# Sixteen tokens of the dense part scored by gathered rows, queries of tokens 128-255 first, two table pieces loaded ahead

## The chip, the cores and the metric

The kernel runs on one core of a Trainium2 chip. The metric is the device time of one execution in microseconds (us). A core has TensorE (PE, with its weight loads PEld), VectorE (DVE), ScalarE (ACT), GpSimd (POOL) and SyncE (SP), which here only issues DMA transfers; 16 DMA engines serve the queues of SP, ACT and POOL. Everything is in fp32, and the trace holds two instructions for each matmul of the program.

## What is computed

The program computes two blocks on 256 tokens of width 1024. The first (attention, a long convolution and a gated feed-forward) is not touched. The second has two layers, each with a mixing part and then this sparse expert layer over two tables of 16,384 rows, `u_tab` and `v_tab`, 64 MB each:

```python
def peer_ffn(xn, wq, sub_keys, u_tab, v_tab):
    q = jnp.matmul(xt, wq).reshape(t, PEER_HEADS, 2, PEER_SUBDIM)
    scores = jnp.einsum('thcd,hcnd->thcn', q, sub_keys)
    sv, si = lax.top_k(scores, PEER_TOPK)
    ...
    idx = jnp.take_along_axis(cand_i, best_p, axis=-1)
    gate = jax.nn.softmax(best_s, axis=-1)
    ...
        act = jnp.einsum('td,thkd->thk', xb, u_tab[ib])
        wgt = jax.nn.gelu(act) * gb
        return jnp.einsum('thk,thkd->td', wgt, v_tab[ib])
```

Each token has 8 heads of 16 chosen experts, so 128 of the 16,384.

## The kernel before

**Two ways to an expert.** Tokens 0 to 151 (`TS` = 152) are scored densely: TensorE multiplies every row of the first table with them, in 32 pieces of 2 MB; a piece gives two *pairs* (pairs of tiles of 128 experts), numbered 0 to 63, `expert_scores`. Tokens 160 to 255 (96, `ROW_TOKENS`) go by gathered rows: one indirect DMA on POOL fetches 128 table rows (128 x 1024 floats, called a *row* here), one for each partition, which stands for 16 tokens x 8 heads and one of the 16 ranks. Tokens 152 to 159 (`MIXED` = 8) are scored by rows (8 tokens x 16 parts, so 8 rows), but weighted densely. So a layer gathers `SROWS` = 8 + 96 = 104 rows of the first table. The second table is then used densely for 160 tokens (`TD`, `expert_values`), with 96 gathered rows for the others.

**Order of a layer's second half.** TensorE computes the queries (`peer_wq_2`, four loads of 2 MB; jobs `pq0` to `pq7`, each two times 128 channels by 256 tokens), and between them the scores against the keys (`sc` jobs, tokens 128-255 and 0-127 in turns). ScalarE copies both out. VectorE then searches (`choose`): four times for tokens 128-255, each with a search over keys and one over candidates. From these it makes the row numbers: TensorE forms a product behind pair 5 (`row_indices`, `IDX_AFTER`), VectorE picks (`pick_indices`), and POOL starts to gather. VectorE goes on with the four searches for tokens 0-127, then the softmax (its exponential on ScalarE behind pair 20) and `gate_ready`.

**Rows.** The ring `GR` has eight slots. The tokens of a row are spread over partitions by ScalarE and TensorE (`replicate`, `spread_rows`). The first 12 rows (`POOL_ROWS`) are multiplied on POOL and summed on ScalarE (`row_product`, `row_sum`); POOL may multiply two rows for each mark `searching` that VectorE sets at the start of a search in the last three choosings. The other rows are dots on VectorE (`row_dots`): six before the gates begin, then 9 for every 4 pairs. A gather waits until its slot was used.

**Gates.** Behind pair 22 TensorE transposes the choice (`selections`), behind pair 24 it forms a small product for the mixed tokens (`mixed_weights`). From then on each pair has one or two batches of four tokens: VectorE makes one-hot rows (`onehots`, line 2290), ScalarE scales them (line 1490), TensorE multiplies them (`gate_tiles`), and VectorE multiplies the result into the activations and does its row dots. All engines run their own lists in order.

**Loads.** SP streams everything through three slots of 2 MB (`stream`): a load waits until the load three places earlier was used up. In the weighting three rows are freed with each piece (`v_used`).

Of the kernel before, what the change touches and what calls it, by code (L numbers as in the profile page):

```python
# [25 lines left out]
P = 128  # L26
D = 1024
# [38 lines left out]
MIXED = GTOK // 2  # L66
MTOPK = TOPK // 2
MSLOTS = NSEL // MTOPK
# [3 lines left out]
SROWS = MTOPK + ROWS  # L72
# [40 lines left out]
def pairs_before(n):  # L113
# [11 lines left out]
COUNTS.update(sbk_ready=3, columns_in=16, layer_params_in=16, keys_in=16, l_squared=8, l_added=6, l_normed=4, x_weighted=KC, z_weighted=KC, mq_scaled=6, column_ready=2, l_inverse=2, sb_exp=3,  # L125
              idx_ready=4, idx_picked=1, chooser=2, replicated=SGROUPS, row_product=POOL_ROWS, row_summed=POOL_ROWS, searching=POOL_ROWS // 2, v_used=XQ - 1, row_acts=SGROUPS, mixed_acts=1, mixed_set=1,
# [66 lines left out]
def build(nc, ins, out):  # L193
    ctx = ExitStack()
    with ctx:
# [86 lines left out]
        def view(start, *shape):  # L282
# [56 lines left out]
        GR = [SQF[:, n * D:(n + 1) * D] for n in range(4)] + [take(D) for _ in range(RING - 4)]  # L339
        XNG = take(2, D)  # L340
        oh_at = a_at[0]
        OH = take(4, BATCH, P)
        SELT = take(3, T)
        YP = [view(oh_at, D), view(oh_at + D, D), XNG[:, 0, :], XNG[:, 1, :]]
# [14 lines left out]
            "columns_in", "layer_params_in", "keys_in", "gate_in", "sb_wexp", "y2_done", "l_squared", "l_added", "l_rooted",  # L359
# [30 lines left out]
        loads, first_tile = [], []  # L390
# [42 lines left out]
        def _(pe):  # L433
# [396 lines left out]
            for layer in range(LAYERS):  # L830
# [163 lines left out]
                def sub_scores(t, b):  # L994
                    jobs.wait_read(pe, f"pq{2 * t + 1}")
# [7 lines left out]
                for t in range(4):  # L1003
                    if t == 1:
                        inverse_columns(2)
                    tile, w = layer_weights("peer_wq_2", t * WSIZE, WSIZE)
                    w = w.rearrange("p (k n) -> p k n", k=KC)
                    for j in range(2):
                        if j == 1:
                            used_up.append(tile)  # L1010
                        channel_job(f"pq{2 * t + j}", w, XG, [j * 256, j * 256 + P],
                                    ready=(s("x_weighted"), since("x_weighted")) if t == 0 and j == 0 else None)
                        if t == 0 and j == 0:
                            added_sums("ls2", 2)
                        if t:
                            sub_scores(t - 1, 1 - j)
                sub_scores(3, 1)
                sub_scores(3, 0)
                pe.wait_ge(s("l_normed"), since("l_normed") + 4)

                def expert_scores(q):

                    tile, w = weights(lambda layer: ins["peer_ut_2"][bass.ds(layer * (XQ * P) + q * P, P), :], WSIZE)
                    w = w.rearrange("p (k n) -> p k n", k=KC)
                    for a in range(2):
                        if a == 1:
                            used_up.append(tile)
# [1735 lines left out]
```

## Time and profile before

| | us |
|---|---|
| median of the runs | 2137.96 (2134.68 to 2140.6, three runs) |
| the profiled execution | 2138.88 |
| its span | 2137.1 |
| PE busy / PEld busy | 2090.6 / 1879.6 |
| DVE / ACT / POOL busy | 1272.1 / 483.1 / 573.4 |

Of the chain of work that ended last, TensorE has 66%, DMA 16% and VectorE 14%. Over the span the core read 614.62 MB. Busy TensorE is not TensorE at its best, as matmuls overlap; a stage is read by what its engines wait for and by the rate of the DMA engines. Times in the rows are us from the start of the span. The first layer's expert part runs from about 640 to 1310, the second's from about 1460 to 2130.

### The profile page before, as it was taken

What the parts mean: (1) busy time and instruction counts of PE and PEld (TensorE: products, weight loads), DVE (VectorE), ACT (ScalarE), POOL (GpSimd) and SP (SyncE); (2) the same over time, 40 slices, a digit from 0 to 9 for tenths busy, and PEclk for the clock granted to TensorE, in tenths of its full rate; (3) what the DMA queues carried; (4) which work ended last, traced back from release to release, by engine and by line L of the source; (5) the groups of instructions that cost most, each with busy time, mean ns of one, the idle gap of its engine ahead of it and who ended that gap; (6) DMA issues with size and microseconds to landing.
All of it is one profiled execution on the core that took longest, in us unless ns stands there. A gap on an engine that the chain in (4) does not pass through costs nothing.

```text
span 2137.1 us, 32229 instructions
## 1 busy us (share of the span) xinstructions
PE 2090.6 (98%) x13230; PEld 1879.6 (88%) x13230; DVE 1272.1 (60%) x2592; ACT 483.1 (23%) x1116; POOL 573.4 (27%) x452
## 2 busy tenths in 40 slices
PE   9998999999999999999999999999999999999999
PEld 6476788887678999999999998578999999999998
DVE  3876312125546897899444445654898889644444
ACT  3115300002431244443000002241224543100000
POOL 0000000000000175565333331000066655433332
PEclk9999999999999999999999999999999999999999
DMA  9641334344333699999999996324499999999997
GB/s 385 259 165 40 138 118 161 135 160 175 138 119 138 236 395 391 416 416 414 409 409 406 409 402 254 150 99 157 159 369 380 415 417 418 408 409 409 406 409 274
DMA packets 115565, 617.88 MB, mean 289 GB/s; under 512 B 10457, under 2 KB 11993, under 8 KB 96986
## 3 DMA queue, kind: packets, MB, share of 16 engines
q1 hardware_dynamic: 57402, 403.78, 47.9%
q0 software_dynamic: 57728, 209.94, 25.0%
q8 instruction: 105, 1.72, 0.3%
q10 hardware_dynamic: 288, 2.10, 0.3%
q14 instruction: 42, 0.34, 0.0%
HBM read 614.62 MB, written 1.15 MB: 288 GB/s over the span
## 4 chain that ended last, share of the span: by engine, by line
PE 66%; DMA 16%; DVE 14%; issue 2%; ACT 2%; SPq 0%; DVEq 0%; ACTq 0%
PE psum L465 64%; DMA arena<-in_peer_v 11%; DMA arena<-in_peer_u,small 4%; DVE arena L2281 3%; DVE arena L2290 2%; PE psum L525 1%; DVE arena L2218 1%; DVE arena L2216 1%; DVE arena L2308 1%; DVE arena L2245 1%; ACT arena L1490 1%; DMA arena<-in_w_mod 1%; DVE arena L2221 1%; DVE arena L2253 0%; DVE arena L2259 0%
## 5 line engine op out<-in xcount | busy, mean ns | idle before, releaser
L465 PE MATMUL psum<-arena 128*128 128x160 f32 (+5 forms) x6390 | 980.0, 315 | 22.0 <-DMA arena<-in_peer_v 10.8
L465 PEld LDWEIGHTS psum<-arena 128*128 128x128 f32 (+1 forms) x6390 | 900.8, 190 | 83.1 <-issue 27.6
L465 PE MATMUL psum<-HT,arena 128*128 128x152 f32 (+1 forms) x5472 | 844.6, 314 | 3.7 <-ACT HT L1311 3.2
L465 PEld LDWEIGHTS psum<-HT,arena 128*128 128x128 f32 x5472 | 793.6, 190 | 41.2 <-issue 5.7
L2333 DVE SCALAR_TENSOR_TENSOR arena<-arena,small 128x1024 f32<-128x1024 f32 x180 | 231.3, 1285 | 298.7 <-DMA arena<-in_peer_v,small 298.7
L2496 POOL DMA_INDIRECT arena<-in_peer_u,small x208 | 273.3, 1314 | 238.5 <-DVE small L2281 145.2
L2496 POOL DMA_INDIRECT arena<-in_peer_v,small x192 | 215.3, 1122 | 359.4 <-PE psum L465 238.7
L2281 DVE CUSTOM_DVE_ANT_0 arena<-arena 128x1024 f32<-128x1024 f32 x184 | 218.4, 1221 | 23.0 <-DMA arena<-in_peer_u,small 22.8
L2507 POOL TENSOR_TENSOR arena<-arena 128x512 f32<-128x512 f32 x12 | 15.5, 1289 | 725.9 <-ACT arena L1343 725.6
L465 PE MATMUL psum<-arena,HT 128*128 128x384 f32 (+3 forms) x544 | 193.1, 511 | 0.5 <-DVE HT L1951 0.5
L465 PEld LDWEIGHTS psum<-arena,HT 128*128 128x128 f32 x544 | 102.8, 191 | 81.3 <-issue 32.5
L1147 ACT ACTIVATE arena<-psum 128x512 f32<-128x512 f32 (+3 forms) x106 | 54.9, 548 | 470.1 <-PE psum L525 310.7
L1490 ACT ACTIVATE arena<-arena 128x128 f32<-128x128 f32 x320 | 102.1, 390 | 196.2 <-DVE arena L2290 196.2
L1928 DVE TENSOR_SCALAR arena<-psum,arena 128x256 f32<-128x256 f32 x22 | 12.0, 544 | 161.9 <-PE psum L465 161.5
L2290 DVE TENSOR_TENSOR arena<-arena,KON 128x1024 f32<-128x1024 f32 x80 | 97.4, 1220 | 3.6 <-ACT arena L1147 3.6
L1343 ACT ACTIVATE arena<-XT 128x512 f32<-128x512 f32 x16 | 10.1, 630 | 344.1 <-DVE XT L2443 291.5
L2308 DVE TENSOR_TENSOR arena<-psum,arena 128x200 f32<-128x200 f32 (+18 forms) x76 | 61.6, 811 | 29.7 <-ACT arena L1497 29.6
L2216 DVE MAX8 arena<-arena 128x8 f32<-128x128 f32 (+1 forms) x192 | 51.7, 325 | 24.4 <-ACT arena L1447 22.2
L1478 ACT ACTIVATE arena<-psum 128x304 f32<-128x304 f32 (+17 forms) x120 | 40.8, 340 | 109.9 <-PE psum L465 109.9
L525 PEld LDWEIGHTS psum<-KON,arena 128*128 128x128 f32 x400 | 45.2, 141 | 21.5 <-DVE arena L1827 9.0
L525 PE MATMUL psum<-KON,arena 128*128 128x128 f32 x400 | 54.5, 275 | 9.0 <-DVE arena L1827 4.3
L2526 POOL TENSOR_TENSOR arena<-arena 128x1024 f32<-128x1024 f32 x24 | 56.7, 2367 | 22.4 <-DVEq L2208 22.2
(261 smaller groups left out, 1128.9 us busy)
## 6 DMA issues: line engine op xcount, KB each, us to landing
arena<-in_peer_ut SPq DMA_DIRECT2D x64, 2048.0 KB, 10.6
arena<-in_peer_v SPq DMA_DIRECT2D x64, 2048.0 KB, 18.1
arena<-in_w_in SPq DMA_DIRECT2D x16, 1536.0 KB, 6.3
arena<-in_w_up SPq DMA_DIRECT2D x11, 2048.0 KB, 7.4
arena<-in_peer_wq SPq DMA_DIRECT2D x8, 2048.0 KB, 7.2
arena<-in_w_mod SPq DMA_DIRECT2D x6, 2048.0 KB, 13.9
arena<-in_w_out SPq DMA_DIRECT2D x6, 2048.0 KB, 7.3
arena<-in_w_down SPq DMA_DIRECT2D x11, 1024.0 KB, 4.9
```

Of the source, the lines that this page charges most:

```text
L465: return pe.matmul(o, a, b, start=start, stop=stop, skip_group_check=True)
L525: last = pe.transpose(ps[0:rows, j * P:(j + 1) * P], part, IDENT)
L1147: act.activation(dst, src, ACT.Copy).then_inc(psum_free[jobs.where[name][0]], 1)
L1478: last = act.activation(WA[:, 2 * m:2 * m + 2, done:TS], ps[:, :, done:TS], ACT.Gelu_apprx_tanh)
L1490: last = act.activation(rows, rows, ACT.Copy, scale=SELT[:, 2, at:at + 1])
L2216: done[n] = steps.later(dve.max(out=v, in_=values))
L2281: dve.tensor_tensor_reduce(out=GR[j], in0=GR[j], in1=XNG[:, g % 2, :], scale=1.0, scalar=0.0, op0=ALU.mult, op1=ALU.add, accum_out=ACTV[:, ...
L2290: dve.tensor_tensor(OH[:, 2 * (n % 2):2 * (n % 2) + 2, :, :], bc(SELT[:, 0:2, at:at + BATCH].unsqueeze(3), P, 2, BATCH, P), bc(IOTA.unsque ...
L2308: dve.tensor_tensor(w, ps[:, :].rearrange("p (x i) -> p x i", x=BATCH)[:, :, 0:2 * m], w, ALU.mult).then_inc(free(f"g{n}"), 1)
L2333: dve.scalar_tensor_tensor(y, GR[j], w, y, ALU.mult, ALU.add).then_inc(s("rows_used"), 1)
L2496: pool.indirect_dma_start(out=GR[j], out_offset=None, in_=rows, in_offset=bass.IndirectOffsetOnAxis(ap=EG[:, n:n + 1].bitcast(U32), axis=0 ...
L2526: pool.tensor_tensor(GR[j], GR[j], XNG[:, group_of(n) % 2, :], ALU.mult).then_inc(s("row_product"), 1)
```

## The change

Sixteen tokens (144 to 159) instead of eight are scored by rows: `TS` is 144, and `SROWS` is 112. The queries are formed for 128 tokens at a time, first all four loads for tokens 128-255, then for tokens 0-127; since three slots hold the four loads, the first load is fetched again for the last job. The keys' scores of a job stand in the middle of the next job. The row numbers are formed behind pair 1 instead of pair 5, in one reduction. Two pieces of the first table (`UA`) are loaded outside the ring, behind the second query load, into the place of ring slots 4 to 7 and of the spread tokens; so the first spread stands behind pair 4 now, and slots 4 to 7 are filled behind pair 1. POOL multiplies 16 rows instead of 12, with marks in all four choosings of tokens 0-127; ScalarE sums five rows in four pairs from pair 6. VectorE does 8 dots before the gates (rows 16 to 23) and then 88 instead of 86.

```diff
-MIXED = GTOK // 2
+MIXED = GTOK
-SROWS = MTOPK + ROWS
+SROWS = SGROUPS * TOPK
-POOL_ROWS, SUM_LAG = 12, 9
-DOTS_BEFORE, DOTS_NUM, DOTS_DEN = 18, 9, 4
+POOL_ROWS, FIRST_SUM = 16, 6
+DOTS_BEFORE, DOTS_NUM, DOTS_DEN = 24, 9, 4
+AHEAD = 2
+QUERY_ORDER = [(1, 0), (1, 1), (1, 2), (1, 3), (0, 1), (0, 2), (0, 3), (0, 0)]
...
-        IDX_AFTER = 5
-        SPREAD_AFTER = [0, 1, 20, 28, 35, 42, 49]
-        IX_SPLIT = [(0, 1), (1, 4), (4, SGROUPS)]
+        IDX_AFTER = 1
+        SPREAD_AFTER = [4, 5, 21, 30, 37, 44, 51]
+        IX_SPLIT = [(0, 4), (4, SGROUPS)]
...
+        UA = [view(ahead_at + n * WSIZE, WSIZE) for n in range(AHEAD)]
...
+                def queries_of(n):
+                    b, t = QUERY_ORDER[n]
+                    if n < 4 or t not in query_tiles:
+                        query_tiles[t] = query_tile(t)
+                    tile, w = query_tiles[t]
+                    ps = begin(f"pq{b}{t}")
+                    for j in range(4):
+                        for k in range(KC):
...
+                            last = mm(ps[:, j * P:(j + 1) * P], w[:, k, j * P:(j + 1) * P],
+                                      XG[:, k, b * P:(b + 1) * P], k == 0, k == KC - 1)
+                        if j == 1 and n:
+                            if n == 1:
+                                inverse_columns(2)
+                            sub_scores(*QUERY_ORDER[n - 1])
+                    if n == 0 or n >= 4:
+                        used_up.append(tile)
...
-                    tile, w = weights(lambda layer: ins["peer_ut_2"][bass.ds(layer * (XQ * P) + q * P, P), :], WSIZE)
+                    if q < AHEAD:
+                        pe.wait_ge(s(f"ahead_in{q}"), since(f"ahead_in{q}") + 16)
+                        w = UA[q]
+                    else:
+                        tile, w = weights(lambda layer: ins["peer_ut_2"][bass.ds(layer * (XQ * P) + q * P, P), :], WSIZE)
...
-                    if 0 <= m - SUM_LAG < POOL_ROWS:
-                        row_sum(m - SUM_LAG)
+                    for n in range(POOL_ROWS):
+                        if m == FIRST_SUM + n * 4 // 5:
+                            row_sum(n)
...
-                          searching=(b, t) in ((0, 1), (0, 2), (0, 3)))
+                          searching=b == 0)
...
-                gathers("peer_u_2", 0, RING)
+                gathers("peer_u_2", 0, 2)
+                jobs.wait_read(pool, f"sc{QUERY_ORDER[7][0]}{QUERY_ORDER[7][1]}")
+                pool.sem_inc(tick, 1)
+                gathers("peer_u_2", 2, 2)
+                jobs.wait_full(pool, f"u{2 * AHEAD - 3}")
+                pool.sem_inc(tick, 1)
+                gathers("peer_u_2", 4, RING - 4)
...
+                    if n == first_query[layer] + 1:
+                        for q in range(AHEAD):
+                            at = (layer * XQ + q) * P
+                            load(UA[q], ins["peer_ut_2"][at:at + P, :], f"ahead_in{q}")
```

Line numbers of the changed kernel differ from those before (matmuls stand at 456 and 516 instead of 465 and 525, gathers at 2501 instead of 2496). On TensorE the rows from the last score jobs of a layer to the middle of the scoring were, before (128x128 from `arena` alone are scores or row numbers, with `KON` the spread tokens):

```order
L465 MATMUL psum<-arena 128x256 x16
L465 MATMUL psum<-arena 128x128 x12
L465 MATMUL psum<-HT,arena 128x152 x16
L525 MATMUL psum<-KON,arena 128x128 x8
L465 MATMUL psum<-HT,arena 128x152 x16
L525 MATMUL psum<-KON,arena 128x128 x8
L465 MATMUL psum<-HT,arena 128x152 x64
L465 MATMUL psum<-arena 128x128 x7
L465 MATMUL psum<-HT,arena 128x152 x240
```

and in the changed kernel, from the queries (all 128x128 now, with the scores among them) on:

```order
L456 MATMUL psum<-arena 128x128 x32
L456 MATMUL psum<-arena,KON 128x256 x2
L456 MATMUL psum<-arena 128x128 x16
L516 MATMUL psum<-KON,rstd 128x128 x2
L456 MATMUL psum<-arena 128x128 x240
L456 MATMUL psum<-HT,arena 128x144 x32
L456 MATMUL psum<-arena 128x128 x7
L456 MATMUL psum<-HT,arena 128x144 x48
L516 MATMUL psum<-KON,arena 128x128 x8
L456 MATMUL psum<-HT,arena 128x144 x16
L516 MATMUL psum<-KON,arena 128x128 x8
L456 MATMUL psum<-HT,arena 128x144 x256
```

The product of the row numbers (x7) moved from behind 96 table matmuls to behind 32, ahead of the two spreads that it stood behind. On POOL the rows from the last products (`TENSOR_TENSOR`) to the weighting's gathers were, before:

```order
L2526 TENSOR_TENSOR arena<-arena 128x1024
L2496 DMA arena<-in_peer_u,small 128x1024 x3
L2474 DMA bounce<-arena 96x128
L2496 DMA arena<-in_peer_u,small 128x1024 x6
L2480 DMA small<-bounce 128x6x16
L2496 DMA arena<-in_peer_u,small 128x1024 x78
L2496 DMA arena<-in_peer_v,small 128x1024 x96
```

and are now, four products and four gathers later:

```order
L2529 TENSOR_TENSOR arena<-arena 128x1024
L2501 DMA arena<-in_peer_u,small 128x1024 x3
L2479 DMA bounce<-arena 96x128
L2501 DMA arena<-in_peer_u,small 128x1024 x6
L2485 DMA small<-bounce 128x6x16
L2501 DMA arena<-in_peer_u,small 128x1024 x82
L2501 DMA arena<-in_peer_v,small 128x1024 x96
```

Behind the transfer of the gates (`small<-bounce`) stand 82 gathers instead of 78. SP's queue in one layer was

```order
L2563 DMA arena<-in_w_in 128x3072 x4
L2563 DMA arena<-in_w_out 128x4096 x2
L2563 DMA arena<-in_peer_wq 128x4096 x4
L2563 DMA arena<-in_peer_ut 128x4096 x32
L2563 DMA arena<-in_peer_v 128x4x1024 x32
```

and is now

```order
L2568 DMA arena<-in_w_in 128x3072 x4
L2568 DMA arena<-in_w_out 128x4096 x2
L2568 DMA arena<-in_peer_wq 128x4096 x2
L2559 DMA arena<-in_peer_ut 128x4096 x2
L2568 DMA arena<-in_peer_wq 128x4096 x3
L2568 DMA arena<-in_peer_ut 128x4096 x30
L2568 DMA arena<-in_peer_v 128x4x1024 x32
```

Two table pieces stand between the second and third query load, and there is a fifth query load.

## Rows read from the trace of the kernel before

**Rows 1.** Stretches of the first layer: each engine's busy time, clock, DMA share and rate

```profile
core 0: us, PE busy (x) PEld busy (x) DVE busy (x) ACT busy (x) POOL busy (x), PEclk, DMA share, GB/s
638.00:702.00 64.00, 63.88 (x329) 57.15 (x329) 42.26 (x182) 10.58 (x19) 1.27 (x1) 1.00 0.39 140
702.00:733.00 31.00, 31.00 (x247) 31.00 (x246) 23.19 (x85) 8.52 (x14) 1.10 (x2) 1.00 0.62 227
733.00:813.00 80.00, 77.51 (x601) 77.06 (x600) 74.78 (x259) 29.71 (x60) 57.39 (x39) 1.00 0.97 379
813.00:852.00 39.00, 39.00 (x314) 39.00 (x314) 31.72 (x55) 20.62 (x58) 21.77 (x17) 1.00 0.99 395
852.00:1017.00 165.00, 162.38 (x1289) 161.58 (x1288) 146.97 (x229) 68.81 (x219) 96.80 (x70) 1.00 1.02 416
1017.00:1310.00 293.00, 287.23 (x2099) 283.90 (x2097) 135.24 (x133) 1.16 (x7) 101.95 (x90) 1.00 1.01 400
```

**Rows 2.** Waits, in total, times, longest: PE and DVE 813 to 1021, PE later

```profile
PE psum L465 <- ACT arena L1490: 2.6, 3, 1.5
PE psum L465 <- DVE arena L2364: 1.4, 1, 1.4
...
DVE arena L2281 <- DMA arena<-in_peer_u,small: 12.4, 13, 2.8
...
PE psum L465 <- DMA arena<-in_peer_v: 5.4, 7, 1.0
```

**Rows 3.** PE in order of time: start, us, instructions merged, idle before

```profile
638.12 7.14 PE L465 MATMUL psum<-arena 128*128 128x256 f32 x32 [0.98 <-DVE XT L2187]
...
701.74 4.30 PE L465 MATMUL psum<-HT,arena 128*128 128x152 f32 x32
...
728.29 1.72 PE L465 MATMUL psum<-arena 128*128 128x128 f32 x14
729.86 62.17 PE L465 MATMUL psum<-HT,arena 128*128 128x152 f32 x480
791.86 1.04 PE L525 MATMUL psum<-KON,arena 128*128 128x128 f32 x8
...
802.27 0.88 PE L525 MATMUL psum<-KON,arena 128*128 128x128 f32 x6 [1.11 <-DVE arena L2390]
...
812.80 0.39 PE L465 MATMUL psum<-KON,arena 128*128 128x8 f32 x2 [1.38 <-DVE arena L2364]
...
819.04 1.05 PE L465 MATMUL psum<-arena 128*128 128x128 f32 x8
819.94 4.30 PE L465 MATMUL psum<-HT,arena 128*128 128x152 f32 x32
```

**Rows 4.** Line 2563, the stream's DMA issues on SP, 612 to 640

```profile
L2563 SPq DMA_DIRECT2D arena<-in_peer_wq x2: 327/328/328, 630.3 to 637.2; - x2
```

**Rows 5.** DVE, choosing: in order of time, and two of the chain

```profile
661.87 0.88 DVE L2216 MAX8 arena<-arena 128x8 f32<-128x128 f32 x4 [8.42 <-ACT arena L1447]
...
675.87 0.24 DVE L2270 TENSOR_SCALAR arena<-arena,base 128x32 f32<-128x32 f32 x1
...
776.72 1.29 DVE arena L2253 x2
...
794.51 1.29 DVE arena L2253 x2
```

**Rows 6.** POOL: three gathers in order of time, and the row products' group

```profile
733.70 1.12 POOL L2496 DMA_INDIRECT arena<-in_peer_u,small  x1 [29.91 <-DVE small L2359]
...
812.20 0.94 POOL L2496 DMA_INDIRECT arena<-in_peer_u,small  x1 [0.31 <-issue]
...
821.66 1.71 POOL L2496 DMA_INDIRECT arena<-in_peer_u,small  x1 [7.62 <-DVE small L2281]
...
L2526 POOL TENSOR_TENSOR arena<-arena 128x1024 f32<-128x1024 f32 x24 | 56.7, 2367 | 22.4 <-DVEq L2208 22.2
```

**Rows 7.** ACT: copies of queries and scores, groups with count, busy us, mean ns

```profile
L1147 ACT ACTIVATE arena<-psum 128x512 f32<-128x512 f32 x84 | 47.4, 596 | 454.2 <-PE psum L525 310.7 <-PE psum L465 143.5
L1447 ACT ACTIVATE arena<-psum,small 128x512 f32<-128x512 f32 x16 | 11.0, 688 | 4.6 <-PE psum L465 4.6
```

More of the change, by code:

```diff
@@ L389, in build @@
         block = ctx.enter_context(nc.Block())
-        loads, first_tile = [], []
+        loads, first_tile, first_query = [], [], []
         ITEMS = [("A", b, h) for b in range(TB) for h in (0, 2, 1, 3)] + \
@@ L1001, in sub_scores, with query_tile @@
                     end(last, name)
-                for t in range(4):
-                    if t == 1:
-                        inverse_columns(2)
+                first_query.append(len(loads))
+                query_tiles = {}
+                def query_tile(t):
                     tile, w = layer_weights("peer_wq_2", t * WSIZE, WSIZE)
[L1007 to L1016, printed above, removed]
@@ L1017, in _ @@
-                sub_scores(3, 1)
-                sub_scores(3, 0)
+                    return tile, w.rearrange("p (k n) -> p k n", k=KC)
+                def queries_of(n):
[6 more added lines that the diff above has]
+                        for k in range(KC):
+                            if n == 0 and j == 0:
+                                pe.wait_ge(s("x_weighted"), since("x_weighted") + k + 1)
+                            last = mm(ps[:, j * P:(j + 1) * P], w[:, k, j * P:(j + 1) * P],
[6 more added lines that the diff above has]
+                        used_up.append(tile)
+                        del query_tiles[t]
+                    end(last, f"pq{b}{t}")
@@ L2351, in pick_indices @@
                             ).then_inc(free(f"ix{half}"), 1)
-                    for part in range(len(IX_SPLIT)):
-                        jobs.wait_read(dve, f"ix{part}")
-                    steps.later(dve.tensor_reduce(ACTV[:, 0:MTOPK], PICK[:, 0:NSEL].rearrange(
-                        "p (j k) -> p k j", k=MTOPK), AX.X, ALU.add))
-                    steps(dve.tensor_reduce(ACTV[:, MTOPK:SROWS].rearrange("p (g k) -> p g k", k=TOPK),
-                                            PICK[:, NSEL:SGROUPS * NSEL].rearrange("p (g h k) -> p g k h", h=PH, k=TOPK),
-                                            AX.X, ALU.add))
+                    for half in range(2):
+                        jobs.wait_read(dve, f"ix{half}")
+                    steps(dve.tensor_reduce(ACTV.rearrange("p (g k) -> p g k", k=TOPK),
+                                            PICK.rearrange("p (g h k) -> p g k h", h=PH, k=TOPK), AX.X, ALU.add))
                     dve.tensor_copy(EG.bitcast(U32), ACTV).then_inc(s("idx_picked"), 1)
@@ L2532, in _ @@
                 for n in range(POOL_ROWS):
-                    if n == MTOPK:
-                        for half in range(2):
-                            jobs.wait_read(pool, f"xn1{half}")
-                        pool.sem_inc(tick, 1)
                     row_product(n)
```

115 lines of the change are left out of this document (52 added, 63 removed).

## The prediction

> **What bounds the kernel now.** I read the table of stretches first. TensorE's clock is granted at its upper level, 2.4 GHz, in every stretch, so no edit here can win or lose by it. In a layer the scoring by the first table runs from 702 to 1017 us and the weighting by the second from 1017 to 1310 [rows 1]. TensorE is busy in nearly all of it, but so are the DMA engines: their share is 0.97 from 733, 1.02 from 852 to 1017, and 1.01 to the end, at 416 and 400 GB/s. Before 733 they are free: 140 and 227 GB/s. The second layer repeats this with spans that differ by about 1 us, so I sum one layer and double it.
>
> Then the waits. From 813 to 1017 TensorE stands 2.6 us for one-hot rows and 1.4 us for a small product, while VectorE stands 12.4 us for gathered rows; after 1017 TensorE waits 5.4 us for table pieces [rows 2]. The weighting takes as long as its bytes: 32 pieces of 128 x 4096 floats (2.097 MB) and 96 rows of 128 x 1024 (0.524 MB) make 117.4 MB, over 400 GB/s 293.5 us, which is the stretch. So from about 850 to 1300 both TensorE and DMA are near full, and the DMA sets the end.
>
> **Dense columns.** A pair of expert tiles is 32 instructions [rows 3]. At 152 columns 480 of them take 729.86 to 791.86, 0.129 us each, 4.13 a pair; at 128 columns eight take 819.04 to 819.94, 0.1125 each. For 144 columns the line between the two gives 0.1236 and a price by columns alone 0.1224; I take 0.123, 3.94 a pair, 0.20 us less. Over 64 pairs that is 12.7 us of TensorE a layer (11.5 to 14).
>
> **Queries.** Now eight jobs of 32 instructions with 256 columns; then eight of 64 with 128 columns, at 0.1125 us 7.2 each. With eight score jobs of eight instructions (0.9 each) and the sums between (1.1) they take 65.9 us from 638.12, so 704.0; the last score job then waits for ScalarE's copy of the last queries, about 1 us (0 to 2), since no job stands between. The table starts at 705.0 instead of 701.74 [rows 3]: 3.3 us later. The fifth query load adds 2.1 MB, in a stretch at 140 GB/s: nothing. The two pieces ahead stand in SP's queue between the second and third query load, which were issued at 630.3 and 637.2 [rows 4]. Four loads, 8.4 MB, take 21 us at 400 GB/s from 630.3, so they are through at about 652; the third query load is needed at 654.5. So 0 us, and without that cover a few (rival three).
>
> **Row numbers earlier.** The first search began at 661.87, and was done 14.2 us later [rows 5]. The scores of tokens 128-255 now come out of half the columns: the first are there after two jobs, the middle product and ScalarE's two copies of 0.6 and 0.7 us [rows 7], at about 655.8, and the next always before VectorE is done. Four searches end at about 712.6. TensorE reaches the product of the numbers after its second pair, 705.0 + 7.9 = 712.9, instead of 728.29 [rows 3]. From there to the first gather it was 5.4 us (733.70, [rows 6]), so gathers start at 718.3, 15.4 us sooner.
>
> **Sixteen row products.** With them on GpSimd (2.37 us each [rows 6]) a search lasts 17.8 us, 776.72 to 794.51, against 14.2 alone [rows 5]: 0.9 us for each of four products. Sixteen give VectorE 3.6 us more, and since each product frees a slot, 24 rows are issued by about 790. The Trainium skill, page SBUF — State Buffer, section SBUF: two separate sides, says that a GpSimd operation and a VectorE operation with two SBUF inputs exclude each other for a whole instruction; by it four more products would cost up to their full 9.5 us, while the trace shows 0.9 each. Either way the cover is large: VectorE's choosing starts about 15 us sooner, and ScalarE's exponential stands behind pair 20, at about 792, in any case. The four more sums on ScalarE, from pair 6, come at about the pace of the products (five in four pairs of 3.9 us); a wait of a few us is covered by the four PSUM banks that hold a pair each. The four more row dots on VectorE fall in its waits.
>
> **Where the gates begin.** The small product after pair 24 (812.80) starts the gated part [rows 3]. From 701.74 it took 111.06 us. Off: 25 x 0.20 = 5.0, and the wait of 1.11 us at 802.27, since VectorE is done sooner. The wait of 1.38 stays: it is a chain from pair 23 over ScalarE's copy, the one-hots and the activations. So 705.0 + 111.06 - 6.1 = 810.0: **2.8 us sooner** (0 to 5).
>
> **The gated part is paid in bytes.** At its start 26 rows were issued (8 + 12 + 6, the last at 812.20; the next waits until 821.66 [rows 6]), so 78 of 104 were to come. Now 8 + 16 + 8 = 32 are issued, of 112: 80 to come. Two more rows are 1.05 MB, at 416 GB/s **2.5 us**. From 813 to 852 the DMA ran at 395 GB/s; faster pairs ask sooner, and if it then ran at 416, that is 39 x 21 GB/s = 0.82 MB, 2.0 us. I take **1.5 us off** (0 to 2). TensorE's 39 x 0.20 = 7.8 us in this part go into waits for one-hots: a pair asks for one piece's half and 2.25 rows, 2.23 MB, which is 5.4 us of DMA against 5.02 before and 4.8 after. So what was gained on TensorE stands behind VectorE's dots, which stand behind rows. The weighting has the same bytes as before: 0.
>
> **Sum.** -2.8 + 2.5 - 1.5 = -1.8 us a layer, -3.6 in all. The profiled execution took 2138.88 us, its span 2137.1; so 2135.3, **2135**. The median of the runs is 2137.96 (2134.68 to 2140.6), 0.9 below the profiled one. About 0.3%, 6.4 us, is what a measurement of this kernel can tell from no change. With the bounds of the terms (-5 to 0, 2.5, -2 to 0, and up to 1 more from other waits) a layer lies between -4.5 and +3.5; the forecast's own range is 2130 to 2146.
>
> **Rivals.**
> One: *TensorE sets the pace, and the rows fit.* Then a layer gains 12.7 + 1.1 - 3.3 = 10.5 us, in all 21: 2118. For it speaks that TensorE stood only 4 us in the gated part, that VectorE's 12.4 us of waits are shorter than the part gained elsewhere, and that gathers start 15.4 us sooner. Against it: 416 GB/s and 1.02 for 165 us, and a weighting stage exactly as long as its bytes. With half of it, 2128.
>
> Two: *the eight rows are not ahead when the gates begin, slower.* The place is GpSimd's queue: each of rows 8 to 21 is issued only behind a product, and a product only behind a mark of VectorE's search, two a mark. If 26 rows are issued at that point instead of 32, 86 are to come: eight more than before, 10.0 us at 1.26 each; less 2.8 and 1.5 that is +5.7 a layer, 2150; if the gates begin no sooner either, 2156. It decides at about 30 rows: below that the change loses. The Trainium skill, page Perfetto Trace Analysis, section Identifying the Most-Contended Engine, tells to optimize first what is occupied most; by that rule an edit that relieves TensorE at the cost of the DMA should lose, and here the trace puts the DMA at 1.02.
>
> Three: *the pieces ahead do not come free.* If the third query load lands late behind them, the table starts later by that much: 5 us late makes -2.8 into +2.2 and the layer +3.2, 2145. The trace is against it, but by some 2 us of room only.
>
> **How the numbers follow.** The forecast 0.45 (of it faster 0.11, within 0.3% 0.32, slower 0.02), rival one 0.27 (faster), two 0.16 (slower), three 0.12 (within 0.08, slower 0.04). So faster 0.38, within 0.40, slower 0.22. The range goes from 2119, which leaves out the fastest part of rival one, to 2147, which leaves out most of rival two.
>
> **What would show it.** In the changed profile: the 144-column instructions at 0.123 us; the first table matmul near 705; the first gather near 718; the small product after pair 24 near 810 with 32 rows issued; DMA at 416 GB/s from about 845 and more TensorE waits for one-hots than 2.6 us; the weighting again 293 us. If the scoring stage ends 8 us or more sooner and the DMA rate is above 416, rival one holds; if fewer than 30 rows are out at 810, rival two; a TensorE wait for a query load is rival three. I am wrong if the DMA had room that the shares do not show.

## The result, and the profile after

| | us |
|---|---|
| the changed kernel, median of ten runs | 2147.18 (2142.35 to 2156.83) |
| the kernel before, ten runs beside it | 2137.52 (2134.68 to 2140.60) |
| ratio | 1.0047, 95% interval 1.0035 to 1.0060 |
| the profiled execution after, its span | 2144.65, 2142.8 |

The change made the kernel slower, by about 10 us by the medians. The forecast was 2135, and the range ended at 2147.0, just under the median. The two profiled executions differ by less, 5.8 us. The changed one reached the queries of the first layer 2.07 us sooner (636.05 against 638.12, [rows 3]); the change does not touch the first block, and over the traces of all runs this start lies between 634.5 and 645.0. From the start of the queries to the end of the weighting its layers took 676.8 and 674.6 us, those before 672.5 and 671.5: 4.3 and 3.2 us more. Times after are compared from the start of the queries on.

First what the page says of bytes; before, 614.62 MB were read. Then the stretches of the first layer, with the columns of [rows 1]:

```profile
HBM read 627.20 MB, written 1.15 MB: 293 GB/s over the span
```

```profile
636.00:656.00 20.00, 19.95 (x175) 19.88 (x176) 7.48 (x25) 2.63 (x6) 2.20 (x2) 1.00 0.91 388
656.00:676.00 20.00, 20.00 (x182) 20.00 (x181) 19.69 (x92) 2.35 (x4) 0.00 (x0) 1.00 0.00 1
676.00:702.00 26.00, 25.31 (x227) 25.12 (x226) 25.52 (x115) 4.69 (x8) 0.00 (x0) 1.00 0.68 249
702.00:736.00 34.00, 33.98 (x281) 33.77 (x281) 31.88 (x125) 10.79 (x19) 16.79 (x12) 1.00 0.64 242
736.00:808.00 72.00, 69.78 (x572) 69.56 (x570) 67.51 (x171) 28.82 (x60) 57.80 (x38) 1.00 0.97 387
808.00:826.00 18.00, 16.29 (x115) 16.29 (x116) 11.11 (x20) 8.70 (x27) 6.87 (x5) 0.81 0.92 351
826.00:851.00 25.00, 25.00 (x211) 25.00 (x210) 22.01 (x38) 13.62 (x38) 15.73 (x12) 1.00 1.00 394
851.00:1017.00 166.00, 158.64 (x1283) 157.56 (x1282) 144.57 (x229) 68.81 (x217) 95.16 (x71) 0.98 1.01 413
1017.00:1313.00 296.00, 286.52 (x2097) 283.70 (x2097) 137.25 (x137) 1.76 (x8) 104.05 (x91) 1.00 1.00 399
```

12.58 MB more are read, 6.29 a layer: eight rows (4.19) and a query load (2.10). The DMA engines do not move them faster: 413 and 399 GB/s where [rows 1] have 416 and 400. What is new is a stretch at 351 GB/s and a clock of 0.81 behind the gates' start. And the DMA stands still for 20 us in the queries, since all three slots and both places ahead are full by then.

TensorE in order of time (start, us, instructions, idle before):

```profile
636.05 7.38 PE L456 MATMUL psum<-arena 128*128 128x128 f32 x64 [0.98 <-DVE XT L2197]
...
702.48 8.01 PE L456 MATMUL psum<-HT,arena 128*128 128x144 f32 x64
710.50 1.83 PE L456 MATMUL psum<-arena 128*128 128x128 f32 x14
...
729.60 62.89 PE L456 MATMUL psum<-HT,arena 128*128 128x144 f32 x512
...
809.71 0.61 PE L456 MATMUL psum<-KON,arena 128*128 128x16 f32 x2 [3.93 <-DVE arena L2369]
810.16 3.76 PE L456 MATMUL psum<-arena 128*128 128x128 f32 x16
```

The small product comes 173.66 us after the queries' start (174.68 before), behind a wait of 3.93 us where [rows 3] have 1.38. VectorE shows why, ahead of it in order of time:

```profile
802.48 1.23 DVE L2292 CUSTOM_DVE_ANT_0 arena<-arena 128x1024 f32<-128x1024 f32 x1 [2.41 <-DMA arena<-in_peer_u,small]
...
804.38 1.23 DVE L2292 CUSTOM_DVE_ANT_0 arena<-arena 128x1024 f32<-128x1024 f32 x1 [0.66 <-DMA arena<-in_peer_u,small]
...
805.53 2.35 DVE L2301 TENSOR_TENSOR arena<-arena,KON 128x1024 f32<-128x1024 f32 x2
809.36 0.29 DVE L2369 TENSOR_TENSOR arena<-small,KON 128x128 f32<-128x128 f32 x1 [1.48 <-ACT small L1479]
```

The last two of the eight dots stand for rows 22 and 23, and the one-hots, ScalarE's scaling and the small product's input stand behind them. GpSimd's gathers in order of time (the first of the layer, rows 22, 23 and 31, then the first and eighth of the second table):

```profile
715.90 1.12 POOL L2501 DMA_INDIRECT arena<-in_peer_u,small  x1 [61.14 <-DVE small L2364]
...
788.75 1.15 POOL L2501 DMA_INDIRECT arena<-in_peer_u,small  x1 [0.30 <-ACT arena L1534]
790.20 0.93 POOL L2501 DMA_INDIRECT arena<-in_peer_u,small  x1 [0.31 <-issue]
...
809.03 0.94 POOL L2501 DMA_INDIRECT arena<-in_peer_u,small  x1 [0.30 <-issue]
...
1008.16 1.10 POOL L2501 DMA_INDIRECT arena<-in_peer_v,small  x1 [0.30 <-issue]
...
1023.87 0.94 POOL L2501 DMA_INDIRECT arena<-in_peer_v,small  x1 [1.76 <-DVE small L2292]
```

Row 22 was asked for at 788.75, and VectorE could start on it at 802.48, 13.7 us later. The waits from the gates to the end of the layer (total, times, longest; VectorE and TensorE from 800 to 1021, then TensorE from 1017 to 1313):

```profile
DVE arena L2292 <- DMA arena<-in_peer_u,small: 22.8, 19, 3.3
...
PE psum L456 <- ACT arena L1501: 7.4, 3, 4.0
...
PE psum L456 <- DMA arena<-in_peer_v: 9.0, 10, 1.6
```

Against [rows 2] VectorE waits 10.4 us more for rows, TensorE 4.8 more for one-hots and 3.6 more for table pieces.

Stage lengths from TensorE in order of time (first / second layer), of every kernel below; the last column is TensorE's granted clock from 5 us ahead of the small product to the weighting:

| | queries | table to small product | to the weighting | weighting | layer | clock |
|---|---|---|---|---|---|---|
| before | 63.6 / 63.6 | 111.1 / 110.9 | 204.3 / 203.7 | 293.4 / 293.2 | 672.5 / 671.5 | 1.00 / 1.00 |
| after | 66.4 / 66.4 | 107.2 / 107.2 | 207.1 / 203.0 | 296.0 / 298.0 | 676.8 / 674.6 | 0.97 / 0.97 |
| e1 | 66.4 / 66.4 | 106.9 / 107.9 | 196.1 / 195.4 | 296.5 / 296.8 | 665.9 / 666.5 | 0.99 / 0.98 |
| e2 | 66.4 / 66.4 | 104.9 / 104.9 | 206.6 / 208.1 | 298.5 / 299.1 | 676.5 / 678.5 | 0.98 / 0.98 |
| e3 | 66.4 / 66.4 | 108.0 / 107.0 | 204.5 / 202.6 | 297.3 / 297.7 | 676.2 / 673.6 | 0.99 / 0.98 |
| e4 | 66.4 / 66.4 | 109.7 / 109.7 | 203.2 / 204.1 | 286.6 / 286.3 | 665.9 / 666.6 | 1.00 / 1.00 |
| e5 | 63.6 / 63.6 | 111.1 / 111.7 | 203.4 / 206.6 | 294.0 / 294.1 | 672.2 / 676.0 | 0.99 / 0.98 |
| e6 | 63.6 / 63.6 | 111.1 / 110.9 | 200.8 / 200.8 | 290.1 / 291.4 | 665.6 / 666.7 | 1.00 / 1.00 |
| e7 | 66.4 / 66.4 | 106.9 / 107.8 | 195.1 / 195.6 | 293.1 / 294.6 | 661.6 / 664.4 | 0.98 / 0.98 |
| e8 | 66.4 / 66.4 | 106.0 / 107.0 | 205.7 / 206.1 | 297.0 / 296.9 | 675.1 / 676.3 | 0.98 / 0.98 |
| e9 | 66.4 / 66.4 | 106.5 / 108.0 | 204.1 / 206.7 | 288.2 / 287.4 | 665.3 / 668.5 | 0.98 / 0.97 |
| e10 | 66.4 / 66.4 | 125.4 / 125.0 | 203.0 / 203.4 | 286.4 / 286.5 | 681.2 / 681.4 | 1.00 / 1.00 |
| e11 | 66.4 / 66.4 | 109.7 / 109.7 | 203.6 / 203.5 | 286.4 / 286.2 | 666.1 / 665.8 | 1.00 / 1.00 |
| e12 | 63.6 / 63.6 | 109.7 / 109.7 | 204.2 / 203.7 | 293.3 / 293.1 | 670.9 / 670.1 | 1.00 / 1.00 |
| e13 | 66.4 / 66.4 | 106.0 / 107.9 | 216.7 / 219.7 | 286.2 / 287.9 | 675.2 / 681.9 | 0.98 / 0.97 |
| e14 | 66.4 / 66.4 | 105.9 / 106.9 | 206.7 / 205.4 | 286.7 / 286.7 | 665.7 / 665.4 | 0.98 / 0.98 |

### The profile page after: what moved, and what is told of

It is laid out like the page before. It is cut to its first block, busy times and chain, and to the rows that moved or that the text cites. A ratio compares the mean times of both kernels' runs of the same rounds, so it can differ in the third digit from the quotient of the medians.

```text
span 2142.8 us, 33317 instructions
## 1 busy us (share of the span) xinstructions
PE 2079.4 (97%) x13742; PEld 1882.1 (88%) x13742; DVE 1297.0 (61%) x2600; ACT 488.5 (23%) x1128; POOL 608.5 (28%) x474
## 4 chain that ended last, share of the span: by engine, by line
PE 70%; DMA 16%; DVE 9%; issue 2%; ACT 1%; POOL 1%; SPq 0%; DVEq 0%; ACTq 0%; POOLq 0%
PE psum L456 68%; DMA arena<-in_peer_v 8%; DMA arena<-in_peer_u,small 7%; PE psum L516 1%; DVE arena L2229 1%; DVE arena L2227 1%; DVE arena L2292 1%; DVE arena L2270 1%; POOL arena L2529 1%; DVE arena L2301 1%; DMA arena<-in_w_mod 1%; DVE arena L2264 1%; DVE arena L2256 1%; DVE arena L2232 1%; ACT arena L1501 0%
## 5 line engine op out<-in xcount | busy, mean ns | idle before, releaser
L456 PE MATMUL psum<-arena 128*128 128x160 f32 (+6 forms) x6902 | 990.6, 305 | 38.1 <-DMA arena<-in_peer_v 18.6
L456 PEld LDWEIGHTS psum<-arena 128*128 128x128 f32 (+2 forms) x6902 | 923.2, 191 | 87.5 <-issue 27.6
L456 PE MATMUL psum<-HT,arena 128*128 128x144 f32 (+1 forms) x5472 | 822.5, 311 | 3.7 <-ACT HT L1325 3.2
L456 PEld LDWEIGHTS psum<-HT,arena 128*128 128x128 f32 x5472 | 773.1, 191 | 41.2 <-issue 5.7
L2501 POOL DMA_INDIRECT arena<-in_peer_u,small x224 | 293.5, 1310 | 310.9 <-DVE small L2292 150.7
L2501 POOL DMA_INDIRECT arena<-in_peer_v,small x192 | 210.2, 1095 | 366.2 <-PE psum L456 224.5
L2292 DVE CUSTOM_DVE_ANT_0 arena<-arena 128x1024 f32<-128x1024 f32 x192 | 228.7, 1220 | 48.3 <-DMA arena<-in_peer_u,small 48.1
L2512 POOL TENSOR_TENSOR arena<-arena 128x512 f32<-128x512 f32 x12 | 15.5, 1289 | 724.9 <-ACT arena L1357 724.6
L1357 ACT ACTIVATE arena<-XT 128x512 f32<-128x512 f32 x16 | 10.1, 630 | 343.1 <-DVE XT L2448 290.4
L2529 POOL TENSOR_TENSOR arena<-arena 128x1024 f32<-128x1024 f32 x32 | 77.1, 2415 | 10.5 <-DVEq L2219 9.1
L2319 DVE TENSOR_TENSOR arena<-psum,arena 128x200 f32<-128x200 f32 (+17 forms) x72 | 56.7, 787 | 23.2 <-ACT arena L1508 23.1
L2229 DVE FIND_INDEX8 arena<-arena 128x8 uint32<-128x128 f32 (+1 forms) x192 | 60.1, 329 | 0.0
```

Of the source, the lines that this page charges most:

```text
L456: return pe.matmul(o, a, b, start=start, stop=stop, skip_group_check=True)
L2229: done[n] = steps.later(dve.max_index(out=iout[:, r * 8:(r + 1) * 8].bitcast(U32), in_max=v, in_values=values))
L2292: dve.tensor_tensor_reduce(out=GR[j], in0=GR[j], in1=XNG[:, g % 2, :], scale=1.0, scalar=0.0, op0=ALU.mult, op1=ALU.add, accum_out=ACTV[:, ...
L2319: dve.tensor_tensor(w, ps[:, :].rearrange("p (x i) -> p x i", x=BATCH)[:, :, 0:2 * m], w, ALU.mult).then_inc(free(f"g{n}"), 1)
L2501: pool.indirect_dma_start(out=GR[j], out_offset=None, in_=rows, in_offset=bass.IndirectOffsetOnAxis(ap=EG[:, n:n + 1].bitcast(U32), axis=0 ...
L2529: pool.tensor_tensor(GR[j], GR[j], XNG[:, 0, :], ALU.mult).then_inc(s("row_product"), 1)
```

## The experiments

Each kernel was timed beside the kernel before on the same chip, whose medians were 2137.78 (e1 to e4), 2138.74 (e5 to e8), 2138.62 (e9 to e12) and 2136.90 (e13, e14). A ratio of 0.0010 is 2.1 us. My theory after the result (A) was that bytes set a layer's length; its rival (B) that TensorE does, through the late small product and the lower clock (C). Two more came up on the way: D, that rows which start early keep a lead that the weighting uses up; E, that the order in which VectorE's dots are written makes the rows late, not the bytes.

**Bytes or TensorE in the changed kernel: e1, e4.** e1 takes bytes out and leaves all instructions:

```diff
+part = 64 if m in range(34, 112, 10) else D
 pool.indirect_dma_start(
-    out=GR[j], out_offset=None, in_=rows, ...
+    out=GR[j][:, 0:part], out_offset=None, in_=ins[table].rearrange("l e (a d) -> (l e a) d", d=part), ...
```

> The changed kernel (2147 us), but of the 112 gathers of the first table in a layer eight (rows 34, 44, ... 104, all in the gated part) fetch 64 numbers a partition instead of 1024, so that 3.9 MB a layer are not read; their tokens' scores are left out. Instructions and waits stay. Theory A, bytes: the changed kernel moves 6.3 MB more a layer, had 5.6 of them done by 78 us after the queries' start and lost some 1.2 MB of lead later; the 1.8 MB left over at 0.408 MB/us are the 4.4 us that a layer is longer. Then this run gives back at least 4.4 us a layer and at most 3.9/0.408 = 9.6: between 2128 and 2138. Theory B, TensorE: the late small product (3.9 us) and the lower clock behind it make the layer longer, and bytes are hidden: 2145 to 2147.

Measured: 2130.56 us, ratio 0.9958 (0.9943 to 0.9973). e4 undoes the token part alone:

```diff
-MIXED = GTOK
+MIXED = GTOK // 2
...
-SROWS = SGROUPS * TOPK
+SROWS = MTOPK + ROWS
...
```

> The changed kernel with the token part undone: eight tokens by rows and 152 columns, as before the change; the order of the queries, the early row numbers, the two pieces ahead and the sixteen products stay. 4.2 MB a layer less than the changed kernel. Theory A, bytes: against the kernel before (2137.5) it needs only the fifth query load more, 2.1 MB, which it has done by the table's start along with 3.5 MB ahead; a layer is up to 5.9 us shorter than before, if TensorE allows: 2126 to 2132. Theory B, TensorE: the queries cost 2.8 us a layer, nothing else is won: 2141 to 2143.

Measured: 2126.70 us, ratio 0.9957 (0.9943 to 0.9972). Both went as A said, and B fell. From 1.0047 to 0.9958 and 0.9957 are 19.0 and 19.2 us, 9.5 and 9.6 a layer, for 3.93 and 4.19 MB: 0.41 and 0.44 MB/us, the rate at which the DMA engines run there (413 and 399 GB/s); the intervals leave some 2 us a layer either way. That e4 gives TensorE its 152 columns back and spares VectorE eight dots, and e1 does neither, makes no difference to the layer (666 us both). e4 is faster than both kernels. All bytes that these runs take out are those of gathered rows; that a byte of a streamed piece costs the same is argued from the full DMA, not shown. (The 5.6 MB in e1's expectation were done by 100 us after the queries' start; 78 is where that slice begins.)

**The same two cuts in the kernel before: e5, e6.**

```diff
-last = mm(ps[:, x * TS:(x + 1) * TS], w[:, k, c:c + P], HT[:, k, 0:TS],
+last = mm(ps[:, x * TS:x * TS + 144], w[:, k, c:c + P], HT[:, k, 0:144],
```

> The kernel before (2137.5 us) with 144 columns in the dense scoring instead of 152 (tokens 144 to 151 are left out of it, nothing takes their place): TensorE saves 0.19 us a pair, 12 us a layer, and no byte changes. Theory A, bytes: DMA sets the end of a layer, so the time stays: 2135 to 2138. Theory B, TensorE sets the pace: 10 us a layer less, 2117.

Measured: 2141.58 us, ratio 1.0009 (0.9997 to 1.0021). No gain. The waits of TensorE in e5, from 700 us to the weighting and in it:

```profile
PE psum L525 <- ACT arena L1510: 5.3, 3, 3.9
PE psum L525 <- DVE arena L2390: 4.3, 1, 4.3
PE psum L465 <- ACT arena L1490: 2.5, 3, 2.0
PE psum L465 <- DVE arena L2364: 1.6, 1, 1.6
...
PE psum L465 <- DMA arena<-in_peer_v: 6.6, 9, 1.0
```

They are 20.3 us against 10.5 in [rows 2] and [rows 3]: 9.8 of the 12 us saved stand there as waits. Not all of them are waits for bytes. The 4.3 us at line 2390 are the end of VectorE's softmax: ahead of the gates VectorE's choosing set the time, and the gates came 111.1 us after the table's start, as before. Behind the gates the spread tokens (line 1510) and the one-hots (line 1490) are waited for, which stand behind VectorE's dots and so behind rows; 39 pairs at 0.19 us less of TensorE each, 7.4 us, made that part 0.9 us shorter in the first layer and 2.9 us longer in the second. The clock there also fell, to 0.99 and 0.98 from 1.00; by an estimate from the table that gave back 2 to 3 us of the saving in a layer. e6 makes e1's edit in the kernel before, with `m in range(30, 104, 10)`.

> The kernel before (2137.5 us), but eight of its 104 gathers of the first table in a layer (rows 30, 40, ... 100) fetch 64 numbers a partition instead of 1024; 3.9 MB a layer are not read, and those scores are left out. TensorE's work stays. Theory A, bytes: up to 9.6 us a layer less, but no more than TensorE's waits from the gated part on (2.6, 1.4 and 5.4 us in the first layer): 2119 to 2125. Theory B, TensorE: 2134 to 2138.

Measured: 2126.63 us, ratio 0.9943 (0.9927 to 0.9959), 12 us, 6 a layer of the 9.4 that TensorE's waits allowed: A's way, just beyond the slow end of its range, and clear of B. So bytes cost the kernel before time as well.

**The late small product and the clock: e2, e3.**

```diff
-DOTS_BEFORE, DOTS_NUM, DOTS_DEN = 24, 9, 4
+DOTS_BEFORE, DOTS_NUM, DOTS_DEN = 22, 9, 4
```

> The changed kernel (2147 us) with six row dots before the gates instead of eight (DOTS_BEFORE 22), so that VectorE does not stand 2.4 and 0.7 us for rows 22 and 23 before the first one-hots. Theory B, TensorE: the small product comes about 2.5 us sooner, its wait falls to about 1.4 us, the clock stays at 1.00 there, about 4 us a layer: 2139. Theory A, bytes: no byte less is moved; what can be won is the hole at 808 to 826 us (352 GB/s against 405 before, 0.95 MB, 2.3 us a layer): 2142.5, and 2147 if the hole goes elsewhere.

Measured: 2143.76 us, ratio 1.0030 (1.0015 to 1.0046).

```diff
-pe.wait_ge(s("mixed_acts"), since("mixed_acts") + 1)
 ps = begin("mixed", UPPER)
+for _ in range(17):
+    mm(ps[:, 0:P], ONES, IDENT, True, True)
+pe.wait_ge(s("mixed_acts"), since("mixed_acts") + 1)
```

> The changed kernel (2147 us), with 17 products of constants (34 instructions of 128x128, about 3.8 us) on TensorE in front of the small product, where it waits 3.9 us; the result is overwritten. The wait's end is not moved, only TensorE is busy until then. Theory C, clock: the 0.81 of the clock behind that wait (16 gate products took 3.76 us against 2.03 before, the next 32 instructions 4.71 against 4.09) goes, 2.2 us a layer: 2142.5. Theory A, bytes: TensorE's time there is not what sets the end: 2146 to 2147.

Measured: 2144.36 us, ratio 1.0032 (1.0020 to 1.0044). TensorE in order of time, e2:

```profile
807.97 0.40 PE L456 MATMUL psum<-KON,arena 128*128 128x16 f32 x2 [1.60 <-DVE arena L2369]
808.22 2.03 PE L456 MATMUL psum<-arena 128*128 128x128 f32 x16
```

and e3:

```profile
807.98 3.96 PE L456 MATMUL psum<-KON 128*128 128x128 f32 x34
812.82 0.40 PE L456 MATMUL psum<-KON,arena 128*128 128x16 f32 x2 [0.88 <-DVE arena L2371]
813.07 2.03 PE L456 MATMUL psum<-arena 128*128 128x128 f32 x16
```

Both did on TensorE what they were made for: the sixteen gate products are back at 2.03 us from 3.76. The stretch of 18 us behind the gates' start then ran at a clock of 1.00 and at 398 (e2) and 383 GB/s (e3) instead of 351. Their ratios lie 3.6 and 3.2 us under the change's, about a third of the loss, but the intervals overlap with its own: neither gain can be told from nothing, and e3 lies between what C and A gave. By A it would come through the DMA's hole that the late product makes. These two runs do not exclude the clock by themselves, as it falls again later in the layer, behind waits for one-hots. The table speaks against it: up to the weighting the clock was 0.97 in the changed kernel and 0.98 to 0.99 in e2 and e3, whose layers are about as long, and e9's second layer is 6.1 us shorter at 0.97.

**What the kept parts are worth: e8, e10, e11, e12.** e8 and e11 take the two pieces ahead out of the changed kernel and of e4:

```diff
-AHEAD = 2
+AHEAD = 0
...
-jobs.wait_full(pool, f"u{2 * AHEAD - 3}")
-pool.sem_inc(tick, 1)
 gathers("peer_u_2", 4, RING - 4)
```

> The changed kernel (2147 us) without the two pieces ahead: all 32 pieces of the first table go through the three slots, and rows 4 to 7 are gathered without a wait for the second pair. Theory A, bytes: 4.2 MB a layer are loaded later; from 701 to 760 us the DMA engines have some 14 us of idle time, which can take part of it, so between 0 and 10 us a layer more: 2147 to 2167, and by half of it 2157. If the pieces ahead only cost (their wait, their place in the queue): 2143 to 2147.

Measured: 2149.52 us, ratio 1.0054 (1.0038 to 1.0069).

> The kernel of e4 (2126.7 us) without the two pieces ahead. In the changed kernel they were worth 1.2 us a layer (2149.5 against 2147.2). In e4 TensorE stands under 4 us from the gated part to the layer's end, so that the bytes' lead is hidden: 2125 to 2128. If the pieces ahead carry the lead: 2132 or more.

Measured: 2127.29 us, ratio 0.9949 (0.9934 to 0.9964). In neither can the two pieces be told from nothing, the 1.2 us a layer of the second expectation included: what they bring forward, the idle time from 701 to 760 us takes in anyway. From 702 to 736 and from 736 to 760 us e8's DMA ran at 319 and 422 GB/s, the changed kernel's at 242 and 355. e10 sets `IDX_AFTER = 5` in e4, e12 sets `IDX_AFTER = 4` in the kernel before.

> The kernel of e4 (eight tokens by rows, 2126.7 us) with the row numbers formed behind pair 5 again, at about 729 us instead of 710; all else stays. Theory D: the rows start some 17 us later, as before the change; the lead at the weighting's start goes, and the queries' 2.8 us stay: 2138 to 2143. If the early row numbers are worth nothing and the sixteen products or the pieces ahead made the gain: 2126 to 2129.

Measured: 2159.29 us, ratio 1.0089 (1.0069 to 1.0109), by the ratios 28 us over e4. The size was far off and the place another: the weighting stayed at 286.5 us, and the small product came 15.5 us later. The sixteen products run as late as the rows, ScalarE sums them between the activations that free TensorE's banks, and TensorE stands behind both, at a lower clock (0.87 from 790 to 815 us; 32 instructions in 6.08 us, 4.30 before the change). e10's TensorE in order of time:

```profile
793.88 6.08 PE L469 MATMUL psum<-HT,arena 128*128 128x152 f32 x32 [2.38 <-ACT arena L1503]
800.80 8.51 PE L469 MATMUL psum<-HT,arena 128*128 128x152 f32 x64 [0.85 <-ACT arena L1503]
812.89 1.97 PE L529 MATMUL psum<-KON,arena 128*128 128x128 f32 x8 [3.59 <-ACT arena L1535]
```

So in e4 the sixteen products need the early row numbers.

> The kernel before (2137.5 us) with one number changed: row numbers behind pair 4 instead of pair 5. VectorE stood 6.75 us for that product, so it and the first gather come about 4.1 us sooner. Theory D: the row stream keeps up to 4 us of lead, which the weighting takes off at 0.6 for each: 2 to 3 us a layer, 2132 to 2134. If an early row is no use, 2137 to 2138.

Measured: 2133.53 us, ratio 0.9980 (0.9971 to 0.9988): faster, as expected, but not by the lead. The weighting stayed at 293.3, and the small product came 1.3 us sooner, as the wait of 1.11 us at 802.27 [rows 3] went. Both the rows and the gates came sooner here, so this run does not part A from B.

**Why the weighting got longer with the same bytes: e9, e13, e14, e7.** e9 is e1's edit with `112 <= m < 120`.

> The changed kernel (2147 us) with the first eight gathers of the second table in a layer (rows 112 to 119) cut to 64 numbers a partition, 3.9 MB a layer less; those products are left out. Scoring is as it was; only the weighting has fewer bytes. Theory D, the row stream's lead: the weighting lasts as long as the row queue is late at its start. In the runs so far the eighth of these gathers was issued at -7.5, -1.5, 3.4, 7.0 and 12.0 us from the weighting's start, and the weighting took 286.6, 290.1, 293.4, 296.0 and 297.0. With 3.9 MB less at its head it falls to TensorE's own 287 to 288: 8 to 9 us a layer, 2129 to 2132. If TensorE or the order of the work sets the weighting: 2145 to 2147.

Measured: 2128.25 us, ratio 0.9955 (0.9938 to 0.9972). From 1.0047 that is 19.7 us, 9.8 a layer, as in e1 and e4; the weighting fell to 288.2 and 287.4. But whether its rows came late for want of bytes, or because the ring was held by dots written late (E), was open. e13 lets the dots be due four pairs sooner:

```diff
-DOTS_BEFORE, DOTS_NUM, DOTS_DEN = 24, 9, 4
+DOTS_BEFORE, DOTS_NUM, DOTS_DEN = 24, 10, 4
```

> The changed kernel (2147 us) with ten row dots for every four pairs instead of nine, so that the 88 dots of the gated part are due behind 35 pairs instead of 39, and the second table's first eight rows are asked for before the weighting starts (their eighth gather was issued 7.0 us after its start in the first layer, in e4 7.5 us before). No byte changes. Theory A, bytes: the wait only moves; the weighting gets shorter by what the scoring gets longer: 2145 to 2149. Theory E, the written order of the dots makes the second table's rows late, not the bytes: the weighting falls from 296 to about 287 to 290 with the scoring as it is, 2131 to 2137.

Measured: 2151.68 us, ratio 1.0066 (1.0046 to 1.0085). TensorE's waits in e13, from the gates to the weighting, then in the weighting:

```profile
PE psum L456 <- ACT arena L1501: 16.0, 11, 5.3
...
PE psum L456 <- DMA arena<-in_peer_v: 0.9, 2, 0.6
```

In the first layer the wait only moves. The weighting is 9.9 us shorter, the part ahead of it 9.6 longer: 9.0 us for pieces became 0.9, and 7.4 for one-hots became 16.0. In the second layer it does more: the weighting is 10.1 us shorter, but the part ahead 16.7 longer (one-hots 17.7 us instead of 4.6, pieces 2.9 instead of 9.6), and the DMA ran at 400 GB/s there instead of 408. So the time lies a little beyond A's range; why the second layer lost more stays open. E fell: the weighting came down to 286.2 and 287.9 us as E said, but not with the scoring as it was.

> The kernel of e4 (2126.7 us) with 144 columns in the dense scoring (tokens 144 to 151 are left out of it), the cut that e5 made in the kernel before. TensorE saves up to 12 us a layer, no byte changes. In e4 the DMA engines ran at 416 GB/s from 850 to 1014 us and at 409 from 1034 on, as in the kernel before. Theory A, bytes: worth nothing here either, 2125 to 2129. If e4 had made TensorE the bound: 2105 to 2115.

Measured: 2124.41 us, ratio 0.9936 (0.9923 to 0.9950), against e4's 0.9957: the intervals overlap, and no gain of 10 us is there. The gates came 3.8 and 2.8 us sooner than in e4, and the part behind them was 3.5 and 1.3 us longer. TensorE's waits ahead of the weighting in e14, where e4 has 2.8 us in all:

```profile
PE psum L469 <- ACT arena L1515: 8.6, 4, 4.0
PE psum L469 <- DVE arena L2392: 2.6, 1, 2.6
```

The weighting, which has its 160 columns in both, took 286 to 287 us in both. e4's stretch there, with the columns of [rows 1], and TensorE's waits for pieces:

```profile
1014.00:1300.00 286.00, 284.83 (x2099) 283.70 (x2098) 132.82 (x128) 1.05 (x7) 98.38 (x88) 1.00 1.01 400
...
PE psum L469 <- DMA arena<-in_peer_v: 0.9, 2, 0.6
```

TensorE is busy for 284.8 of 286 us: some 286 to 287 us is its own length, and a weighting is longer when its first rows come late.

e7 is e1 with `m in range(33, 112, 3) and m < 105`.

> The changed kernel (2147 us) with 24 of its 112 gathers of the first table in a layer cut to 64 numbers a partition (rows 33, 36, ... 102), 11.8 MB a layer less; their scores are left out. By bytes alone it would be 29 us a layer less. Theory A with TensorE as the next limit: TensorE's waits of the layer go (7.4 for one-hots, 9.0 for table pieces, some of the 3.9 at the small product), and nothing more: 17 to 20 us a layer, 2107 to 2113. If after eight narrow rows (2130.6) nothing is left to win, another wait bounds: 2128 to 2131.

Measured (four runs): 2123.25 us, ratio 0.9922 (0.9896 to 0.9949). That is between both ranges: of 11.8 MB a layer only some 13 us came back. One-hots were waited for no more, and the part ahead of the weighting was no shorter than with eight narrow rows (195 us): there TensorE is the next limit. The weighting still took 293 to 295 us at 402 GB/s, with its eighth gather 3.5 us after its start in the first layer. That the ring cannot take the second table's rows before the last dots, so that bytes saved in the scoring can't all be spent in the weighting, is argued from this row; no run changed the order in e7.

## Why the prediction was wrong, step by step

- **DMA sets the end from 850 to 1300.** Right for the two kernels compared, and the runs show it (e1, e6 and e9 by bytes, e5 and e14 by columns); in e4 the weighting is at TensorE's own length. The rates held too: 413 and 399 GB/s. The Trainium skill, page Perfetto Trace Analysis, section Engine Utilization, bounds a core running alone by its 16 DMA engines at about 435 GB/s; this case agrees: none of the 40 slices of either page is above 418 GB/s.
- **144 columns at 0.123 us.** Right: 62.89 us for 512, 0.1228. Of the saving the sum took only the 5.0 us ahead of the gates. In e5, with the row numbers still behind pair 5, VectorE's choosing took even these (4.3 us of wait); in e14 the gates did come sooner, and the part behind them got longer by about as much.
- **Queries.** The table started 66.4 us after the queries (66.9 forecast), and the wait for ScalarE was 0.69. No query load was late: rival three fell.
- **Row numbers.** The product at 710.50 and the first gather at 715.90 are 712.6 and 718.0 on the clock of before; 712.9 and 718.3 were forecast.
- **32 rows out at the gates.** Right, the 32nd was asked for at 809.03, and the 24th at 790.20 (about 790 forecast). Rival two fell by its condition; its price of eight rows, 10.0 us, is about what e1, e4 and e9 measured (9.5 to 9.8), without its condition.
- **The wait of 1.38 stays, and the row dots fall in VectorE's waits.** Wrong: it became 3.93. Rows 22 and 23 took 13.7 us from issue to use with the DMA full, and the chain to the small product goes through their dots. The gates came 1.0 us sooner, not 2.8.
- **The sum, -2.8 + 2.5 - 1.5.** This is the step that failed. I counted rows from the gates on, two more, as if the six issued ahead of them cost nothing; and I took TensorE's 2.8 us, and 1.5 us of a higher rate, off a stretch whose end I had given to the DMA. Gates that begin sooner bring no bytes: in e14 they came 3.8 us sooner and the part behind them was 3.5 us longer. Measured, the gates gave 1.0 us in both layers instead of 2.8, the part behind them cost 2.8 and -0.7 us instead of 1.0 (2.5 less 1.5), and the weighting 2.6 and 4.8 instead of 0. In bytes: 6.29 MB more a layer, of which the changed kernel had 4.6 to 5.6 more done than the one before from 100 to 170 us after the queries' start, and 4.5 from 600 to 640 us after it; the hole at 351 GB/s cost about 0.5 and a slower stretch (398 from 916 to 956, 414 before) 0.6. 1.8 MB at 0.408 MB/us are 4.4 us, measured 4.3; in the second layer 4.75 were done, which leaves 3.8 us, measured 3.2. This is an account of the trace; what shows that the bytes decide are e1, e4 and e9.
- **The weighting as before, 0.** Wrong, by +2.6 and +4.8 us. "As long as its bytes" was no check, since the 400 GB/s came from the same stretch: e4 has the same table and rows to weight and took 286.6 us. The stage takes what the scoring leaves: its first rows are fetched in the scoring's last 9 us. The eighth was issued 7.0 us after the weighting's start (3.4 before, 7.5 ahead of it in e4), and in the order of e4, before and after it took 286.6, 293.4 and 296.0 us.
- **No edit can win or lose by the clock.** Wrong: the clock fell, to 0.81 over 18 us, behind a wait of 3.93 us. As the cause of the loss the clocks in the table speak against it.
- **Rival one**, that the rows fit and TensorE sets the pace, fell: the scoring ended 380.8 us after the queries' start, 379.0 before, where it asked for 8 us sooner; e5 and e14 agree.
- **The rule beside rival two.** The Trainium skill, page Perfetto Trace Analysis, section Identifying the Most-Contended Engine, says to find the most contended engine, the DMA judged by its HBM utilization, and to optimize that one first. Here it was the better guide: at 416 GB/s and a share of 1.02 [rows 1] that was the DMA, TensorE was relieved at its cost, and the kernel lost.

## What to carry to other kernels

Where transfers set a stage's end, price an edit by its bytes over the whole stretch between two idle times of the DMA engines, at the rate in the profile, and take no credit for compute that gets shorter inside it; bytes issued early are free only if they go into time in which the engines stood. A stage that has "the same bytes" still inherits the debt of the stage ahead of it, so look at what is prefetched at the border. And before a table of orders is tuned, move one wait on purpose: if it comes back elsewhere at the same size or larger, as in e13, that order is not what bounds.

## What the runs showed of the hardware that I had not expected

TensorE's clock fell behind single waits in an otherwise full stretch. After 3.93 us of standing, 16 products took 3.76 us instead of 2.03, close to the 4.06 that the lower level (1.2 GHz) would make of them, and the granted clock over 18 us was 0.81; with the same wait filled by products of constants (e3), or shortened to 1.60 us (e2), they took 2.03 at 1.00. The next 32 instructions took 4.71 us instead of 4.09, so that TensorE paid about 2.3 us here. What the layer pays is less: with this drop gone, e3's layers were 0.6 and 1.0 us shorter than the changed kernel's, which is within the noise (0.3% of the time is about 3 us a layer).
